# Routing a mixture of experts in two batches instead of one

**Profiler page.** How to read it: one execution, slowest core, us unless ns; L and a number is a source line. 1 busy time by engine, 2 the same in 40 slices (tenths; PEclk the granted TensorE clock), 3 DMA queues, 4 the chain that set the end, 5 groups by cost and what they waited for, 6 DMA issues and landing times.

```text
span 1833.4 us, 22531 instructions
## 1 busy us (share of the span) xinstructions
PE 1556.5 (85%) x6596; PEld 1174.7 (64%) x6597; DVE 1230.1 (67%) x1772; ACT 761.9 (42%) x827; POOL 671.5 (37%) x441
## 2 busy tenths in 40 slices
PE   2998999899979986940499999999999999999930
PEld 1886765775658543430387878787787878787720
DVE  4598678957876965354165956568743656597858
ACT  2322212211212011130266866577654566688823
POOL 4470322122301130317454735354232545473615
PEclk9999999999989987955699999999999999999975
DMA  5978641843155412013378987779944777899974
GB/s 221 366 264 328 203 171 69 266 151 134 53 178 209 157 63 75 23 69 139 83 255 270 368 295 241 247 264 368 378 139 129 256 249 276 269 369 367 380 236 191
DMA packets 132521, 401.87 MB, mean 219 GB/s; under 512 B 9584, under 2 KB 11120, under 8 KB 123632
## 3 DMA queue, kind: packets, MB, share of 16 engines
q1 hardware_dynamic: 110544, 324.20, 47.7%
q0 software_dynamic: 14992, 51.45, 11.4%
q10 hardware_dynamic: 6944, 25.69, 3.5%
HBM read 323.13 MB, written 78.71 MB: 219 GB/s over the span
## 4 chain that ended last, share of the span: by engine, by line
PE 61%; DVE 21%; DMA 7%; issue 6%; POOL 3%; ACT 2%; ACTq 0%; DVEq 0%; POOLq 0%; SPq 0%
PE bank L559 8%; PE bank L658 7%; PE bank L656 7%; DVE bank L990 7%; PE bank L657 7%; PE bank L522 5%; PE bank L524 5%; PE bank L523 5%; PE bank L693 4%; PE bank L694 4%; PE bank L698 3%; DMA piece<-in_w_down 3%; DVE w_lo L1224 2%; POOL token_lists L1388 2%; DMA piece<-in_w_gate 2%
## 5 line engine op out<-in xcount | busy, mean ns | idle before, releaser
L1224 DVE TENSOR_TENSOR w_lo<-piece,w_hi 128x2048 fp32r<-128x2048 f32 x192 | 426.1, 2284 | 1.4 <-ACT w_hi L876 1.0
L876 ACT ACTIVATE w_hi<-piece 128x2048 fp32r<-128x2048 f32 x192 | 361.5, 1911 | 25.7 <-DMA piece<-in_w_down 16.0
L656 PE MATMUL bank<-w_hi,xT_hi 128*128 128x512 f32 x736 | 287.4, 391 | 1.8 <-DVE xT_lo L1228 1.8
L658 PE MATMUL bank<-w_hi,xT_lo 128*128 128x512 f32 x736 | 287.6, 391 | 0.0
L657 PE MATMUL bank<-w_lo,xT_hi 128*128 128x512 f32 x736 | 287.3, 390 | 0.0
L559 PE MATMUL bank<-wout,yT 128*128 128x512 f32 x512 | 225.2, 599 | 13.4 <-issue 13.3
L990 DVE SCALAR_TENSOR_TENSOR bank<-vbuf,par,bank 128x512 f32<-128x512 f32 x348 | 231.7, 748 | 0.1
L522 PE MATMUL bank<-hT_hi,wsp 128*128 128x512 f32 x544 | 217.4, 400 | 3.0 <-DVE hT_lo L973 3.0
L524 PE MATMUL bank<-hT_hi,wsp 128*128 128x512 f32 x544 | 212.8, 391 | 0.0
L523 PE MATMUL bank<-hT_lo,wsp 128*128 128x512 f32 x544 | 212.4, 390 | 0.0
L559 PEld LDWEIGHTS bank<-wout,yT 128*128 128x128 f32 x512 | 97.5, 192 | 132.8 <-issue 131.4
(11 more groups left out here) (182 smaller groups left out, 2324.5 us busy)
## 6 DMA issues: line engine op xcount, KB each, us to landing
piece<-in_w_gate SPq DMA_DIRECT2D x64, 1024.0 KB, 8.8
piece<-in_w_up SPq DMA_DIRECT2D x64, 1024.0 KB, 11.2
piece<-in_w_down SPq DMA_DIRECT2D x64, 1024.0 KB, 13.0
wsp<-w_in_split SPq DMA_DIRECT2D x51, 1024.0 KB, 4.9
w_in_split<-wsp SPq DMA_DIRECT2D x17, 1024.0 KB, 5.5
res<-in_w_in SPq DMA_DIRECT2D x17, 512.0 KB, 8.2
xin<-in_x SPq DMA_DIRECT2D x16, 512.0 KB, 6.2
h_scratch<-xin ACTq DMA_DIRECT2D x16, 512.0 KB, 6.8
```

What stands on the lines that cost most here:

```text
L656: T.matmul(bank, lhs_hi, rhs_hi, start=start, stop=False)
L658: return T.matmul(bank, lhs_lo, rhs_hi, start=False, stop=stop)
L876: A.activation(w_hi[p][:], piece[p][:], ACT.Copy).then_inc(S["w_hi_done"], 1)
L1224: V.tensor_tensor(w_lo[p][:], piece[p][:], w_hi[p][:].bitcast(F32), ALU.subtract).then_inc(S["w_lo_done"], 1)
```

**Timings so far.**

| what | value |
|---|---|
| median of 3 runs | 1837.67 us (1837.21 to 1839.57) |
| the profiled execution | 1835.45 us, span 1833.4 us |
| mean granted TensorE clock | 0.932 |
| TensorE busy | 1556.5 us (85%) |
| VectorE busy | 1230.1 us (67%) |
| ScalarE busy | 761.9 us (42%) |
| GpSimd busy | 671.5 us (37%) |
| DMA | 401.87 MB, 219 GB/s over the span |
| chain that ended last | TensorE 61%, VectorE 21%, DMA 7%, issue 6%, GpSimd 3%, ScalarE 2% |

**Task.**

```
h  = layer_norm(x)
z  = h @ w_in                       # 2176 columns, shared by three causal mixers
mix = concat(gated conv (3 taps), gated conv (31 taps) with layer norm, 4 pooling windows) @ w_out
h  = layer_norm(alpha * h + mix)
probs = softmax(h @ router_w + router_b)        # 32 experts in 8 groups of 4
group = argmax(sum of the 2 largest probs of each group)
e1, e2 = the 2 largest in that group; gates = their probs / their sum
f  = sum over k of gates[k] * expert[e_k](h)    # silu(h @ w_gate) * (h @ w_up), then @ w_down; hidden 512
out = layer_norm(alpha * h + f)
```

**Modification.** Routing is done in two batches of tiles: tiles 0 to 11 (the first three chunks, whose logits are there before the last chunk's mixing product), and tiles 12 to 15.

- VectorE: the routing is cut into `route_logits`, `route_group`, `route_experts` and `route_slots`, each for one batch. Those of batch 0 are put between the takes of the last chunk's mixing product; those of batch 1 follow behind it, and then the blocks as before.
- TensorE: `prefix(0)`, the two products for batch 0 with 12 x 32 = 384 columns, stands between the two halves of tile 2 of the last mixing product; `prefix(1)`, with 128 columns, stands where the single one was, in other banks.
- ScalarE: the exponential for batch 0 stands ahead of the last chunk's first `norm_mix`.
- GpSimd: `list_entries(b, k)` issues the scatters of batch `b` and choice `k`: 12 between the second and third `affine_mix` of the last chunk, 12 behind the fourth, then 4 and 4.
- The routing's scratch starts at 26 x 1024 elements a partition instead of 36 x 1024, and `slot_i` lies outside of it.
- VectorE's waits ahead of the routing for the stores (`h2_st`) move to GpSimd, ahead of its wait for the lists; behind the blocks VectorE waits for its own last slots.

```diff
+SPLIT = (NC - 1) * TPC
+ROUTED = (slice(0, SPLIT), slice(SPLIT, NT))
-    _under = mr("under", [P, 36 * D])
+    _under = mr("under", [P, 26 * D])
+    PREFIX, TOTAL = (6, 5), (7, 3)
 # TensorE
-            for i in range(3):
-                mix(NC - 1, i)
+            def prefix(b):
+                pe.wait_ge(S["assigned"], b + 1)
+                flat = asg[:, ROUTED[b], :].rearrange("p t e -> p (t e)")
+                n = flat.shape[1]
+                T.matmul(psum[PREFIX[b]][:, 0:n], con_s[:, TRI0:TRI0 + P], flat, start=True, stop=True).then_inc(S["prefix_ready"], 1)
+                T.matmul(psum[TOTAL[b]][:, 0:n], onesr[:], flat, start=True, stop=True).then_inc(S["prefix_ready"], 1)
+            mix(NC - 1, 0)
+            mix(NC - 1, 1)
+            mix_half(NC - 1, 2, 0)
+            prefix(0)
+            mix_half(NC - 1, 2, 1)
             route_transposes(NC - 1, 0)
             route_logits(NC - 1, 0)
             mix(NC - 1, 3)
...
+            prefix(1)
 # ScalarE
             conv_b_sigmoid(NC - 1)
+            def probabilities(b):
+                act.wait_ge(S["exp_in"], b + 1)
+                A.activation(pr[:, ROUTED[b], :], lr[:, ROUTED[b], :], ACT.Exp).then_inc(S["exp_out"], 1)
+            probabilities(0)
             norm_mix(NC - 1, 0)
...
+            probabilities(1)
 # VectorE
+            def route_slots(b):
+                tt = ROUTED[b]
+                n = tt.stop - tt.start
+                dve.wait_ge(S["prefix_ready"], 2 * b + 2)
+                for t in range(tt.start, tt.stop):
+                    at = (t - tt.start) * E
+                    ch.step(V.tensor_tensor(base[:, t + 1, :], base[:, t, :], psum[TOTAL[b]][:, at:at + E], ALU.add))
...
+            route_logits(0)
+            mix_take(NC - 1, 0, 0)
+            route_group(0)
+            mix_take(NC - 1, 0, 1)
+            mix_stats(NC - 1, 0)
+            route_experts(0)
+            for i in range(1, 3):
                 mix_take(NC - 1, i, 0)
+                if i == 2:
+                    route_slots(0)
                 mix_take(NC - 1, i, 1)
                 mix_stats(NC - 1, i)
+            mix_take(NC - 1, 3, 0)
+            mix_take(NC - 1, 3, 1)
+            mix_stats(NC - 1, 3)
+            route_logits(1)
+            route_group(1)
+            route_experts(1)
+            route_slots(1)
 # GpSimd
+            def list_entries(b, k):
+                pool.wait_ge(S["slots_ready"], 2 * b + k + 1)
+                for t in range(ROUTED[b].start, ROUTED[b].stop):
+                    Q.indirect_dma_start(out=list_dram, out_offset=bass.IndirectOffsetOnAxis(ap=slot_i[:, k, t:t + 1], axis=0),
+                                         in_=entry_s[:, t, k, :], in_offset=None).then_inc(S["list_st"], 16)
+            pool.wait_ge(S["list_pad_st"], 16 * PADD)
+            affine_mix(NC - 1, 0)
+            affine_mix(NC - 1, 1)
+            list_entries(0, 0)
+            affine_mix(NC - 1, 2)
+            affine_mix(NC - 1, 3)
+            list_entries(0, 1)
+            list_entries(1, 0)
+            list_entries(1, 1)
+            for i in range(TPC):
+                pool.wait_ge(S[f"h2_st{i}"], 32 * NC)
             pool.wait_ge(S["list_st"], 16 * 2 * NT)
```

More of the change, by code:

```diff
@@ L173, in program @@
     lg = sb("lg", [P, NT, E])
+    slot_i = sb("slot_i", [P, 2, NT], I32)
     rb = sb("rb", [P, E])
@@ L233, in program @@
     slot_f = mr("slot_f", [P, 2, NT])
-    slot_i = mr("slot_i", [P, 2, NT], I32)
     cmpb = mr("cmpb", [P, E, MAXB])
@@ L1126, in _ @@
             conv_b_norm(NC - 1)
[L1127 to L1130, removed]
             ch = Chain(dve, "route_steps")
[L1134 to L1157, removed]
@@ L1158, in _, with route_logits @@
-            ch.until(ch.n)
-            ch.step(V.tensor_reduce(gs[:], pairs[:], AXX, ALU.max))
-            ch.step(V.tensor_reduce(gmx[:], gs[:], AXX, ALU.max))
+            over = lambda a, n, m: a.unsqueeze(1).to_broadcast([P, n, m])
+            wide = lambda a, n: a.unsqueeze(2).to_broadcast([P, a.shape[1], n])
+            ie, ig, i4 = con_s[:, IE0:IE0 + E], con_s[:, IG0:IG0 + G], con_s[:, IG0:IG0 + EG]
+            gate_to = entry_s[:].bitcast(F32)
+            def route_logits(b):
+                tt = ROUTED[b]
+                n = tt.stop - tt.start
+                dve.wait_ge(S["logits_evac"], tt.stop)
+                ch.step(V.tensor_tensor(lr[:, tt], lg[:, tt], over(rb[:], n, E), ALU.add))
+                ch.step(V.tensor_reduce(rsm[:, tt], lr[:, tt], AXX, ALU.max))
+                V.tensor_tensor(lr[:, tt], lr[:, tt], wide(rsm[:, tt], E), ALU.subtract).then_inc(S["exp_in"], 1)
@@ L1165, in first_index @@
                 ch.step(V.tensor_scalar(value, value, -float(n), float(n), ALU.mult, ALU.add))
-                ch.step(V.tensor_tensor(value, value, iota, ALU.add))
+                ch.step(V.tensor_tensor(value, value, over(iota, value.shape[1], n), ALU.add))
                 ch.step(V.tensor_reduce(out_, value, AXX, ALU.min))
[L1170 to L1191, removed]
-            ch.step(V.memset(base[:, 0, :], 0.0))
-            V.tensor_tensor(asg[:], oh[:, 0], oh[:, 1], ALU.add).then_inc(S["assigned"], 1)
-            dve.wait_ge(S["prefix_ready"], 2)
@@ L1196, in _ @@
[L1196 to L1209, removed]
@@ new lines, in route_group @@
+            def route_group(b):
+                tt = ROUTED[b]
+                n = tt.stop - tt.start
+                dve.wait_ge(S["exp_out"], b + 1)
+                ch.step(V.tensor_reduce(rsm[:, tt], pr[:, tt], AXX, ALU.add))
+                ch.step(V.reciprocal(rsm[:, tt], rsm[:, tt]))
+                ch.step(V.tensor_tensor(pr[:, tt], pr[:, tt], wide(rsm[:, tt], E), ALU.mult))
+                p4 = pr[:].rearrange("p t (g k) -> p t g k", k=EG)
+                for t0 in range(tt.start, tt.stop, 4):
+                    t4 = slice(t0, t0 + 4)
+                    for m, (a, z) in enumerate(((0, 1), (0, 2), (0, 3), (1, 2), (1, 3), (2, 3))):
+                        ch.open(V.tensor_tensor(pairs[:, t4, :, m], p4[:, t4, :, a], p4[:, t4, :, z], ALU.add))
+                ch.until(ch.n)
+                ch.step(V.tensor_reduce(gs[:, tt], pairs[:, tt], AXX, ALU.max))
+                ch.step(V.tensor_reduce(gmx[:, tt], gs[:, tt], AXX, ALU.max))
+                first_index(gs[:, tt], gmx[:, tt], ig, G, gmx[:, tt])
+                ch.step(V.tensor_tensor(goh[:, tt], over(ig, n, G), wide(gmx[:, tt], G), ALU.is_equal))
+                for k in range(EG):
+                    ch.open(V.tensor_tensor(bigm[:, tt, k * G:(k + 1) * G], p4[:, tt, :, k], goh[:, tt], ALU.mult))
+                ch.until(ch.n)
+                ch.step(V.tensor_reduce(ing[:, tt], bigm[:, tt].rearrange("p t (k g) -> p t k g", g=G), AXX, ALU.add))
@@ new lines, in route_experts @@
+            def route_experts(b):
+                tt = ROUTED[b]
+                n = tt.stop - tt.start
+                for k in range(2):
+                    ch.step(V.tensor_reduce(top[:, k, tt], ing[:, tt], AXX, ALU.max))
+                    ch.step(V.tensor_copy(toh[:, tt], ing[:, tt]))
+                    first_index(toh[:, tt], top[:, k, tt], i4, EG, tix[:, k, tt])
+                    if k == 0:
+                        ch.step(V.tensor_tensor(toh[:, tt], over(i4, n, EG), wide(tix[:, k, tt], EG), ALU.is_equal))
+                        ch.step(V.scalar_tensor_tensor(ing[:, tt], toh[:, tt], -2.0, ing[:, tt], ALU.mult, ALU.add))
+                    ch.step(V.scalar_tensor_tensor(tix[:, k, tt], gmx[:, tt], float(EG), tix[:, k, tt], ALU.mult, ALU.add))
+                    ch.step(V.tensor_tensor(oh[:, k, tt], over(ie, n, E), wide(tix[:, k, tt], E), ALU.is_equal))
+                V.tensor_tensor(asg[:, tt], oh[:, 0, tt], oh[:, 1, tt], ALU.add).then_inc(S["assigned"], 1)
+                ch.step(V.tensor_tensor(rsm[:, tt], top[:, 0, tt], top[:, 1, tt], ALU.add))
+                ch.step(V.reciprocal(rsm[:, tt], rsm[:, tt]))
+                for k in range(2):
+                    ch.open(V.scalar_tensor_tensor(gate_to[:, tt, k, 2], top[:, k, tt], 1.0 / ALPHA, rsm[:, tt], ALU.mult, ALU.mult))
+                ch.until(ch.n)
@@ new lines, in route_slots @@
+            def route_slots(b):
+                tt = ROUTED[b]
+                n = tt.stop - tt.start
+                dve.wait_ge(S["prefix_ready"], 2 * b + 2)
+                for t in range(tt.start, tt.stop):
+                    at = (t - tt.start) * E
+                    ch.step(V.tensor_tensor(base[:, t + 1, :], base[:, t, :], psum[TOTAL[b]][:, at:at + E], ALU.add))
+                ch.step(V.tensor_tensor(slot[:, tt], base[:, tt, :], psum[PREFIX[b]][:, 0:n * E].rearrange("p (t e) -> p t e", e=E), ALU.add))
+                for k in range(2):
+                    ch.step(V.tensor_tensor(bigm[:, tt], oh[:, k, tt], slot[:, tt], ALU.mult))
+                    ch.step(V.tensor_reduce(rank_f[:, k, tt], bigm[:, tt], AXX, ALU.add))
```

(18 more changed lines are left out.)

2 lines of the change are left out of this document (removed).

**Outcome.** Change in run time: -1.7%.

The changed kernel took 1807.16 us (four runs, 1804.93 to 1809.76) against 1837.44: a ratio of 0.983 with an interval of 0.982 to 0.985, 30 us faster. Repeated later beside other kernels it was 1804.45 against 1838.01, ratio 0.981 (0.980 to 0.983). The forecast was 1802, its range 1788 to 1811.

What follows compares the result with a forecast made beforehand. Bound: serial routing on VectorE and 32 GpSimd scatters between last logits and first expert product. 41.6 - 4.9 - 1.2 = 35.5 us off 1835.45 gives 1799.95; median 2.2 above, so 1802, range 1788 to 1811.

Steps and rivals of the forecast that it cites:

- The hold by GpSimd: Last mixing product: GpSimd scaling tile 0 blocks VectorE's `route_experts(0)`, so TensorE waits 4.5 us ahead of tile 2.
- The clock: Behind that standstill in the last mixing product, TensorE runs at half clock for a while, costing 1.5 us.
- The prefix product: TensorE, last mixing product: two added products of 384 columns for batch 0 cost 1.3 us.
- Batch 1: Routing of the last four tiles on VectorE: 14.2 us from last logits to first slots instead of 30.7.
- GpSimd's queue: Twelve scatters at 1.27 us precede `affine_mix(3, 2)`, which still ends with 3 us of margin, costing the path 0.
- The rival with GpSimd as the bound: First twelve scatters slow to 2.2 us each, `affine_mix(3, 2)` comes 8 us past the margin: 1810 us; chance 12%.
- The last eight scatters: Behind batch 1's slots: three before VectorE's low splits, five beside them, losing 5.5 us; last starts 41.6 us sooner.
- Landing: The last scatter lands among the loads of expert 1, in 7.2 us rather than 2.1: +4.9 us.
- Read: The list read, 5.10 us alone, meets the last 3 us of expert 1's loads: +1.2 us.
- The experts' stage as it is: From the first expert product on, the stage stays unchanged; expert 1's pieces are in by 845, before that product.
- The rival on the slower side: TensorE's clock needs the longer rest before the experts' stage, which is stretched: 1845 us in all; chance 4%.

Runs made afterwards that it cites:

- the kernel in which GpSimd waits: Changed kernel, but GpSimd waits for batch 0's assignment (`asg`) before it scales tile 0 in the last chunk: 1799.96 us, ratio 0.979.
- the kernel with the early take: Changed kernel, but VectorE takes the first half of tile 1 ahead of `route_experts(0)`, not behind it: 1798.36 us, ratio 0.978.

**Why the prediction held, and what was mis-sized.**

In brackets stands what was forecast; behind it, what was measured. Times after the change are counted from the start of the last mixing product.

- *The time.* 1807.16 and 1804.45 against 1802: 5 and 2.5 us off, inside the range. Counted to the first product the gain was 34.7 and 34.3 us (35.5). That it comes so close is luck in part. The last logits came 0.9 us later than forecast, batch 1 took 0.5 longer and the read 2.1; against that the last scatters lost 1.5 us less and the first of them came 0.6 sooner behind its slots. The rest of the 5 us is the scatter of the experts' stage (842.3 to 847.0 us for the same kernel).
- *The hold by GpSimd* (4.5 us of TensorE waiting; bounds 0 and 4.7): 3.85, at the take that was named. That it was this meeting, and not the number of steps, is shown by the kernel in which GpSimd waits. That short steps can be held like long ones, open in the prediction, is settled by 2.27, 2.35 and 2.19 us for steps on 48, 12 and 1 elements.
- *The clock* (1.5 us; bounds 0 and 3): mis-sized. It cost 2.9, next to the upper bound: 9.89 us for a half tile instead of 7.03. With the wait gone, so was this. In the kernel with 1.56 us of waiting the half tile took 7.13.
- *The prefix product* (1.3): two of 0.65. The last logits were copied 88.6 us behind the start of the mixing product instead of 80.3: 8.2 later, forecast 7.3.
- *Batch 1* (14.2 us from the logits to the slots): 14.7, `asg` 10.1 behind the start of the first step (forecast 9.9), the products 1.4 (1.1), the slots 3.1 (3.2).
- *GpSimd's queue* (3 us of margin for the `affine_mix` behind twelve scatters, each 1.27): the scatters were 1.27, the operation ended at 792.83, and TensorE's wait ahead of tile 2 was 1.92 as before. The rival with GpSimd as the bound didn't come. But lateness is not the only price of a queue: in the kernel with the early take, where the mixing ran earlier, the same queueing cost 2.1 us by what it held on VectorE.
- *The last eight scatters* (three ahead of the splits and five beside them; the last starts 41.6 us sooner): four ahead and four beside, one at 2.15 and three at 1.90, the last 42.4 us sooner.
- *Landing* (+4.9): +4.7. Some 3.7 of it are from the loads, which leave 3.06 when they are moved away, and 0.9 from the split that holds the last scatter.
- *Read* (+1.2; bounds 0 and 7): mis-sized, +3.3, all from the loads: 5.11 with these moved away. The prediction had the loads run from 827 to 845 and shared only the first 3 us of the read with them. In the profile the DMA engines were full from 833 us on through the whole read (843.84 to 852.24), so 8 us were shared and not 3. The upper bound of 7 rests on a misread row: the second line of the earlier trace rows is not of the gathers (L1400) but of the additions of finished rows to `row_sums` (L1404). How long the gathers took in the experts' stage, no row shows.
- *The experts' stage as it is*: 842.3 us before and 842.3 in the repetition, 847.0 in the first profile. The rival on the slower side, a clock that needs the rest, falls: TensorE rested 39 us ahead of that stage instead of 70, and the stage took no longer in the repetition.

**What to carry to other kernels.**

Work put into an engine's idle time is paid for by what that engine shares: look up what the neighbour runs in that slot, and charge a meeting with up to the whole of the neighbour's operation, however short one's own step is. Where serial work is taken off a path, ask which transfers now fall on its end; holding back loads that weren't needed yet gave 6 us on top of the 34. And where a queue has slack, put the operation whose end others wait for first, and the rest in what remains.

**What the runs showed of the hardware.**

A VectorE step on a single element a partition took 2.19 us beside a GpSimd operation on 128x1024, 0.16 alone; a GpSimd copy of 8 elements took 2.26 beside a VectorE subtraction on 2048, 0.20 alone. In the kernel with the early take, a VectorE copy and a VectorE tensor_scalar of 48 elements were held as well (1.85 and 2.21 us), which read one SBUF tile only. Not every step is held: beside a GpSimd operation, reductions kept their 0.2 us, steps that read PSUM their 0.7 and a tensor_scalar of one element its 0.15.

The Trainium skill (SBUF — State Buffer, "SBUF: two separate sides") has the pair of ports locked exclusively for the whole instruction. The steps of 2.27 and 2.35 us beside operations of 2.35 and 2.34 agree, and so does the hold in the other direction.

A scatter of 128 entries of 16 bytes landed in 2.1 us with quiet DMA engines, in 3.0 to 3.3 when a VectorE subtraction held its issue, and in 6.3 to 7.4 with 1 MB loads beside it too; a read of 1 MB took 5.1 to 5.2 us alone and 8.2 to 9.0 with the loads beside it.

TensorE's clock: behind 3.85 us of standing still a half tile took 9.89 us, behind 1.56 us it took 7.13, and without a wait 7.03.
